# Readout by token tile inside the output projection of a two-block model, with weights in a ring of four

## The chip, the cores and the metric

One core of one Trainium2 chip. The time is the device time of one execution, in microseconds (us), as the median of several runs; the profile is of one more execution of the same program. The engines are PE (matmul), DVE and POOL (elementwise), ACT (activation functions, copies) and SP, which here only issues transfers (DMAs).

## The reference

A model of two blocks works on 1024 tokens of width 1024, in fp32. The second block and the experts of the first are untouched by the change. What matters is the first block's mixer, which joins two branches token by token and multiplies the result by `w_out`:

```python
def mlstm_readout(h, z, x_c, ml_norm, ml_skip):
    hf = h.transpose(0, 2, 1, 3)
    hn = hf * lax.rsqrt(jnp.mean(hf * hf, axis=-1, keepdims=True) + EPS)
    hn = hn.reshape(B, T, ML_INNER).astype(z.dtype) * ml_norm
    return jax.nn.sigmoid(z) * (hn + ml_skip * x_c)

def merge(y_mla, y_ml, g_mla, g_ml, w_out):
    return (jax.nn.sigmoid(g_mla) * y_mla + jax.nn.sigmoid(g_ml) * y_ml) @ w_out
...
        x = x + g1[:, None, :] * out_l
        h_l = modulate(rmsnorm(x, norm2[l]), sh2, sc2)
```

`y_mla` is what attention gives (8 heads of 128), `h` what the recurrent stage gives (4 heads of 256, both directions summed). After the projection come the norm of x, the router's logits and their softmax.

## The kernel before, in words

One program, laid out in stages one after the other. The arrays lie with 128 partitions in front; "tile" below is a token tile of 128 tokens, of which there are 8, and D is 1024, as 8 channel tiles of 128.

*Attention* (`attention`, L1236) runs over 8 heads and 8 query tiles. PE multiplies queries and keys, DVE finds the maximum and normalises the weights (L1631), PE turns them (L1489) and multiplies by the values; DVE copies the output into `yT` (L1664). POOL's part is `gate(head)`: x = xc · skip (L1385), x = x · s1 (L1388), and, once the head's eight tiles are out, y = y · sm (L1394) and y = y + x (L1396). `s1` is the sigmoid of z times that of the gate, `sm` the gate of attention. The order on POOL is fixed by the loop: the next head's L1385 stands behind this head's L1396. During head 1, DVE also has steps of the recurrent stage's gate rows to do ("gate-row chain"), put between the query tiles by an index n (L1690 to L1728).

*The recurrent stage* (`mlstm`, L1790) has 4 heads of 16 steps and leaves `hs` (tokens in the partitions).

*The readout* (`readout`, L2122) is a block of its own: the norm's factors (DVE, ACT L2160, DVE L2172), hs scaled by them (DVE's four even tiles at L2176, ACT's four odd ones at L2165), then for each channel tile t eight turns on PE (L2153), on DVE the product with the norm's weight and s1 (L2181), and the addition of yT, by POOL for even t (L2143) and by DVE for odd t (L2185). SP loads s1 (L2136), and in `merge_operands` all that the projection needs: w_out in one transfer of 4 MB (L2114), the router's weights (L2115) and four rows spread over the partitions (L2116 to L2119).

*The output projection* (`merge`, L2188) starts when that block has ended. Each operand is split in a high and a low part (w: ACT L2302, DVE L2332; tiles: ACT L2297, DVE L2326), and PE multiplies in three terms (L2243 to L2245), 48 products of 512 columns for a tile. When tile n is multiplied, DVE runs iteration n: h·g1 (L2362), the addition to x (L2364), the norm (L2366, L2368, L2369, L2370), the split of a later tile and the softmax of an earlier one. PE does logits and turns (`turn_rows`, L2260) of earlier tiles in the midst of tile n's products. POOL stores x and h2 (L2226, L2227); SP loads x of tile n+2 when tile n is stored (L2219), since there are two buffers. `program` (L3818) calls the stages.

## Time and profile before

| what | value |
|---|---|
| median of 3 runs | 3481.26 us (3480.83 to 3482.57) |
| the profiled execution | 3479.47 us |
| its span | 3477.7 us |
| PE busy | 3196.2 us (92%) |
| DVE, ACT, POOL busy | 1885.4, 1429.8, 664.7 us |
| recurrent stage | about 1201 to 1439 us of the span |
| readout | 1440.0 to 1468.3 |
| first product of the projection | 1471.90 |
| tiles 1 to 7 of the projection | 1484.8 to 1582.5 |

The span runs from the first instruction to the last of the profiled execution. All places ("at 1471.9") are microseconds from its start. A row of a timeline gives the start, the duration, the engine, the line of the kernel, the operation, what is written from what, and in brackets how long the engine had been idle and who released it. "PEclk" and the granted clock are the share of full speed that PE was given.

### The profile page before, as it was taken

Reading aid. Unit: us, or ns where it says so; the run is one execution under the profiler, and the core shown is the slowest. Engines: PE = TensorE matmul, PEld = TensorE weight load, DVE = VectorE, ACT = ScalarE, POOL = GpSimd, SP = SyncE. Lnnn points to the kernel's source line nnn. Section 1 sums busy time; section 2 is a strip of 40 time slices with the busy share of each in tenths; the row PEclk is TensorE's granted clock in tenths of the full one; section 3 lists DMA queues with packets and bytes.
Section 4 is the critical chain, followed back from the end, with each engine's and each line's share of the span. In section 5 each row is a group of like instructions: output and inputs, shape, how many; then the busy total and the mean of one; then the engine's idle time right before and its main releaser. Section 6 shows DMA issues by size and latency. Waiting matters only on the chain. (4 is left out here: it accounts for less than half of the span.)

```text
span 3477.7 us, 43030 instructions
## 1 busy us (share of the span) xinstructions
PE 3196.2 (92%) x17109; PEld 2585.9 (74%) x17109; DVE 1885.4 (54%) x2569; ACT 1429.8 (41%) x1981; POOL 664.7 (19%) x453
## 2 busy tenths in 40 slices
PE   7989999989999999793999999699998998999989
PEld 3867776778787777683878787588887776887767
DVE  4357875454434354656788888533516544153653
ACT  3222222433333344432777777441117534212740
POOL 2200001012111255301454555320000003000000
PEclk7999999999999999896999999899999998999999
DMA  6317655011000141325999999521101134111012
GB/s 203 118 53 235 197 189 174 24 32 45 25 27 24 60 119 60 134 99 200 362 376 388 378 389 375 185 77 50 34 19 36 49 103 172 59 43 45 13 73 85
DMA packets 245425, 463.38 MB, mean 133 GB/s; under 512 B 23647, under 2 KB 135384, under 8 KB 245228
## 3 DMA queue, kind: packets, MB, share of 16 engines
q1 hardware_dynamic: 227368, 401.70, 32.9%
q0 software_dynamic: 15264, 57.70, 4.9%
q8 instruction: 141, 2.31, 0.3%
q10 hardware_dynamic: 2596, 1.20, 0.1%
q14 instruction: 56, 0.46, 0.0%
HBM read 405.34 MB, written 55.22 MB: 132 GB/s over the span
## 5 line engine op out<-in xcount | busy, mean ns | idle before, releaser
L2660 DVE TENSOR_TENSOR exp_wl<-wts_raw,exp_wh 128x2048 fp32r<-128x2048 f32 x144 | 394.7, 2775 | 104.4 <-ACT exp_wh L2620 104.4
L2620 ACT ACTIVATE exp_wh<-wts_raw 128x2048 fp32r<-128x2048 f32 x192 | 368.1, 1919 | 194.9 <-PE exp_gate L2549 63.5
L2840 PE MATMUL pr_ps<-l_h_high,pr_wh 128*128 128x512 f32 (+1 forms) x896 | 335.5, 374 | 0.0
L2841 PE MATMUL pr_ps<-l_h_low,pr_wh 128*128 128x512 f32 (+1 forms) x896 | 329.7, 368 | 0.0
L2842 PE MATMUL pr_ps<-l_h_high,pr_wl 128*128 128x512 f32 (+1 forms) x896 | 329.1, 367 | 0.0
L2519 POOL TENSOR_TENSOR exp_wl<-wts_raw,exp_wh 128x2048 fp32r<-128x2048 f32 x48 | 228.6, 4763 | 264.9 <-ACT exp_wh L2620 264.9
L886 PE MATMUL in_ps<-iw_h_high,in_wh 128*128 128x512 f32 (+1 forms) x696 | 270.1, 388 | 0.0
L887 PE MATMUL in_ps<-iw_h_low,in_wh 128*128 128x512 f32 (+1 forms) x696 | 265.3, 381 | 0.0
L888 PE MATMUL in_ps<-iw_h_high,in_wl 128*128 128x512 f32 (+1 forms) x696 | 264.8, 381 | 0.0
L3014 DVE TENSOR_TENSOR pr_wl<-two_raw,pr_wh 128x512 fp32r<-128x512 f32 x84 | 57.7, 691 | 334.3 <-ACT pr_wh L2920 333.0
L1115 DVE SCALAR_TENSOR_TENSOR g_scratch<-g_scratch,g_c 128x512 f32<-128x512 f32 x240 | 181.6, 784 | 26.2 <-DVE g_scratch L1115 12.1
L2840 PEld LDWEIGHTS pr_ps<-l_h_high,pr_wh 128*128 128x128 f32 x896 | 169.7, 189 | 30.4 <-issue 2.4
L2841 PEld LDWEIGHTS pr_ps<-l_h_low,pr_wh 128*128 128x128 f32 x896 | 169.7, 189 | 29.9 <-issue 2.4
L2842 PEld LDWEIGHTS pr_ps<-l_h_high,pr_wl 128*128 128x128 f32 x896 | 169.3, 189 | 27.9
L1620 DVE TENSOR_REDUCE att_st<-att_sc 128x1 f32<-128x1280 f32 x64 | 95.4, 1491 | 170.5 <-PE att_sc L145 170.4
L886 PEld LDWEIGHTS in_ps<-iw_h_high,in_wh 128*128 128x128 f32 x696 | 133.3, 192 | 36.6 <-issue 12.6
L2920 ACT ACTIVATE pr_wh<-two_raw 128x512 fp32r<-128x512 f32 x88 | 55.3, 630 | 253.6 <-PE pr_ps L2842 253.6
L1578 ACT ACTIVATE att_pT<-att_tb 128x512 f32<-128x512 f32 x128 | 76.4, 597 | 199.2 <-PE att_tb L1489 199.2
L887 PEld LDWEIGHTS in_ps<-iw_h_low,in_wh 128*128 128x128 f32 x696 | 133.4, 192 | 24.5 <-issue 0.8
L888 PEld LDWEIGHTS in_ps<-iw_h_high,in_wl 128*128 128x128 f32 x696 | 132.9, 191 | 25.0
L1099 DVE TENSOR_TENSOR in_wl<-g_pre,in_wh 128x512 fp32r<-128x512 f32 x73 | 61.9, 860 | 126.0 <-ACT in_wh L985 120.3
L985 ACT ACTIVATE in_wh<-g_pre 128x512 fp32r<-128x512 f32 x76 | 47.8, 629 | 174.3 <-PE in_ps L888 174.3
(528 smaller groups left out, 7366.9 us busy)
## 6 DMA issues: line engine op xcount, KB each, us to landing
wts_raw<-in_w_e_gate SPq DMA_DIRECT2D x64, 1024.0 KB, 9.6
wts_raw<-in_w_e_up SPq DMA_DIRECT2D x64, 1024.0 KB, 9.1
wts_raw<-in_w_e_down SPq DMA_DIRECT2D x64, 1024.0 KB, 7.6
g_scratch<-in_w_mod SPq DMA_DIRECT2D x80, 512.0 KB, 4.6
two_raw<-in_w_in SPq DMA_DIRECT2D x84, 256.0 KB, 3.0
g_pre<-in_w_in SPq DMA_DIRECT2D x74, 256.0 KB, 4.5
mod_w<-in_w_mod SPq DMA_DIRECT2D x4, 2048.0 KB, 12.0
wo_w<-in_w_out SPq DMA_DIRECT2D x2, 4096.0 KB, 12.8
```

The source lines that it names most:

```text
L886: nc.tensor.matmul(out, wh[:, slot, k, :], hi, start=h == 0 and k == 0, stop=False)
L887: nc.tensor.matmul(out, wh[:, slot, k, :], lw, start=False, stop=False)
L888: mm = nc.tensor.matmul(out, wl[:, slot, k, :], hi, start=False, stop=h == 1 and k == KH - 1)
L1115: ins = dve.scalar_tensor_tensor(a, mw[:, u % QUARTERS, k, :], g.c2[:, blk, 2 * q + k, s:s + 1], bias[:] if q == 0 and k == 0 else a, ALU. ...
L1578: act.activation(pT[:, t % 2, t0:t0 + tn, :].rearrange("p t d -> p (t d)"), tb[:, b, 0:tn * P], ACT.Copy).then_inc(free[b], 1)
L1620: dve.tensor_reduce(st[:, t % 2, 0:1], sc[:, t % 2].rearrange("p b n -> p (b n)")[:, 0:N_ALL], AX.X, ALU.max).then_inc(maxed, 1)
L2519: pool.tensor_tensor(wl[:, POOL_SLOT], raw[:, m % RAW_RING], wh[:, POOL_SLOT].bitcast(F32), ALU.subtract).then_inc(low_pool, 1)
L2620: act.activation(wh[:, m % RING], raw[:, m % RAW_RING], ACT.Copy).then_inc(high, 1)
L2660: dve.tensor_tensor(wl[:, m % RING], raw[:, m % RAW_RING], wh[:, m % RING].bitcast(F32), ALU.subtract).then_inc(low, 1)
L2840: nc.tensor.matmul(out, wh[:, slot, k, :], hi, start=h == 0 and k == 0, stop=False)
L2841: nc.tensor.matmul(out, wh[:, slot, k, :], lw, start=False, stop=False)
L2842: mm = nc.tensor.matmul(out, wl[:, slot, k, :], hi, start=False, stop=h == 1 and k == KH - 1)
```

## The change

The readout as a block of its own is gone; its work is done tile by tile within the projection.

- In attention, POOL multiplies s1 by the norm's weight for each head (new L1396) and stores the result to memory (L1399); the gated y is stored too (L1408). `yT` is released after attention; the recurrent stage's first write into `hs` waits until y is stored.
- At the end of the recurrent stage's list of transfers SP loads, for tiles 0 and 1, y and s1 (`tile_operands`, new L2137, 8 pieces of 128 tokens to a partition), and the first four blocks of w_out (`out_weights`, L2142), which lies in a ring of four.
- In the projection ACT scales tile n (`scale`), PE turns it (`turn_hs`), DVE multiplies by s1 (`gate`, new L2368), POOL adds y (`add`), ACT and DVE split the sum. For tile 0 DVE and ACT share the work in halves, and DVE does the addition. `gate(n + 3)` stands in iteration n of DVE, behind the addition to x.
- SP's list: x of tile 0, g1, the last four blocks of w_out (each when an earlier one is split), a2, n2, b2, the router's weights, x of tile 1; then for n from 2 the operands of tile n, and x of tile n − 1.
- The gate-row chain of attention moves: the start rows from index 6 to 7, the scan from 8 to 9, beside the two steps that stood at 9, two copies from 9 to 10.

The diff, cut to its core:

```diff
@@ attention @@
-        GATE_IN, INPUT_IN, BACK, TOPS, BEGIN, COLT = 1, 2, 3, (4, 5), 7, (10, 11, 12, 13)
+        GATE_IN, INPUT_IN, BACK, TOPS, BEGIN, COLT = 1, 2, 3, (4, 5), 8, (10, 11, 12, 13)
...
                     pool.wait_ge(x_gated, head + 1)
+                    s = s1[:, j:j + 1, :]
+                    pool.tensor_tensor(s, s, g.pa[:, PA_MLN + head:PA_MLN + head + 1].rearrange("p (o n) -> p o n", o=1).to_broadcast(
+                        [P, 1, N_LAT]), ALU.mult).then_inc(s1_normed, 1)
+                    pool.wait_ge(s1_normed, head + 1)
+                    pool.dma_start(g.s1m_dram[head], s1[:, j, :]).then_inc(s1m_out[j], 16)
...
                         pool.tensor_tensor(y, y, x[:, :, cols], ALU.add).then_inc(y_gated, 1)
+                        pool.wait_ge(y_gated, head + n + 1)
+                        pool.dma_start(g.y_dram[head, :, cols], g.yT[:, head, cols]).then_inc(g.y_stored, 16)
...
-                    elif n == 6:
+                    elif n == 7:
...
-                    elif n == 8:
+                    elif n == 9:
                         step(dve.tensor_tensor_scan(m_max[:], gg[:], gg[:], ms[:], ALU.max, ALU.max))
...
-                    elif n == 9:
                         dve.tensor_scalar(qr[forth, G_WK, :], gg[forth, :], m_max[forth, P - 1:P], None, ALU.subtract)
...
+                    elif n == 10:
                         dve.tensor_copy(rowx[forth, 0, :], m_max[forth, :])
@@ mlstm, end of SP's list @@
+                for n in range(2):
+                    tile_operands(sp, g, n)
+                for k in range(W_RING):
+                    out_weights(sp, g, k)
@@ mlstm, ACT @@
+                    if gm == 0:
+                        act.wait_ge(g.y_stored, 16 * (HEADS - 1 + LAST_PIECES))
@@ @@
+W_RING = 4
+
+def tile_operands(sp, g, n):
+    cols = slice(n * P, (n + 1) * P)
+    for dst, src in ((g.ys, g.y_dram), (g.sm1, g.s1m_dram)):
+        sp.dma_start(dst[:, n % 2], src[:, :, cols].rearrange("k p n -> p k n")).then_inc(g.ys_in[n % 2], 16)
+
+def out_weights(sp, g, k):
+    sp.dma_start(g.w_out[:, k % W_RING], g.io["w_out"][k * P:(k + 1) * P, :]).then_inc(g.w_in[k % W_RING], 16)
@@ merge, SP @@
-                for n in range(LT):
+                def rows_in(n):
                     if n >= 2:
                         sp.wait_ge(stored[n % 2], 32 * (n // 2))
                     sp.dma_start(x[:, n % 2, :], io["x"][n * P:(n + 1) * P, :]).then_inc(x_in[n % 2], 16)
+                rows_in(0)
+                sp.dma_start(g1[:], spread(g.modrow[0, 2 * D:3 * D])).then_inc(g1_in, 16)
+                for k in range(W_RING, KD):
+                    sp.wait_ge(w_low, k - W_RING + 1)
+                    out_weights(sp, g, k)
...
+                rows_in(1)
+                for n in range(2, LT):
+                    if n == 2:
+                        sp.wait_ge(summed_halves, 2)
+                    else:
+                        sp.wait_ge(summed, n - 2)
+                    tile_operands(sp, g, n)
+                    if n >= 3:
+                        rows_in(n - 1)
+                rows_in(LT - 1)
@@ merge, POOL @@
+                def add(n):
+                    if n < LT:
+                        pool.wait_ge(gated, 2 * n + 2)
+                        pool.tensor_tensor(mt[:, n % 2], mt[:, n % 2], g.ys[:, n % 2], ALU.add).then_inc(summed, 1)
...
+                    add(n + 3)
                     pool.wait_ge(h2_done, n + 1)
@@ merge, PE @@
+                def turn_hs(n):
...
+                            pe.wait_ge(scaled, 2 * n + b + 1)
+                            if n:
+                                pe.wait_ge(gated, 2 * n)
...
-                        if k == 1 and n >= 2:
+                        if k == (6 if n == 0 else 0):
+                            turn_hs(n + 2)
+                        if k == 2 and n >= 2:
                             logits_of(n - 2)
@@ turn_rows @@
                     pe.wait_ge(h2t_done, 2 * n)
+                    pe.wait_ge(gated, 2 * min(n + 4, LT))
@@ merge, DVE @@
+                def gate(n):
+                    if n < LT:
+                        dve.wait_ge(g.ys_in[n % 2], 32 * (n // 2 + 1))
+                        dve.wait_ge(hs_turned, 2 * n + 2)
...
+                        dve.tensor_tensor(mt[:, n % 2], tp[:].rearrange("p b (k n) -> p (b k) n", k=4), g.sm1[:, n % 2],
+                                          ALU.mult).then_inc(gated, 2)
...
                     dve.tensor_tensor(x[:, j, :], x[:, j, :], h2[:, j, :], ALU.add).then_inc(x1_done, 1)
+                    gate(n + 3)
                     dve.wait_ge(squared, n + 1)
```

SP's list from the end of the recurrent stage on, before:

```order
L2136 DMA rdo_s<-g_s_dram 128x1024 x8
L2114 DMA mw_w_out<-in_w_out 128x8x1024
L2115 DMA mw_wr<-in_w_router 128x8x16
L2116 DMA mw_g<-g_modrow 128x1024
L2117 DMA mw_b<-g_modrow 128x1024
L2118 DMA mw_a<-g_modrow 128x1024
L2119 DMA mw_n<-in_norm 128x1024
L2132 UNCONDITIONAL_BRANCH
L2214 UNCONDITIONAL_BRANCH
L2219 DMA mrg_x<-in_x 128x1024 x8
```

and with the change, from the second group of w_out on (`g_ys` and `g_sm` are the operands y and s1 of a tile):

```order
L2142 DMA g_w_out<-in_w_out 128x1024 x4
L2190 DMA mrg_a<-g_modrow 128x1024
L2191 DMA mrg_n<-in_norm 128x1024
L2192 DMA mrg_b<-g_modrow 128x1024
L2193 DMA mrg_wr<-in_w_router 128x8x16
L2183 DMA mrg_x<-in_x 128x1024
L2137 DMA g_ys<-g_y_dram 128x8x128
L2137 DMA g_sm<-g_s1m_dram 128x8x128
L2137 DMA g_ys<-g_y_dram 128x8x128
L2137 DMA g_sm<-g_s1m_dram 128x8x128
L2183 DMA mrg_x<-in_x 128x1024
L2137 DMA g_ys<-g_y_dram 128x8x128
```

What was one list of loads is now a list in which two loads of operands follow each load of x, which itself waits for a store.

POOL in attention, at a head's boundary, before:

```order
L1394 TENSOR_TENSOR g_yT<-g_yT,att_sm 128x1024
L1396 TENSOR_TENSOR g_yT<-g_yT,att_xc 128x1024
L1385 TENSOR_TENSOR att_xc<-att_xc,g_pa 128x1024
L1388 TENSOR_TENSOR att_xc<-att_xc,att_s 128x1024
L1394 TENSOR_TENSOR g_yT<-g_yT,att_sm 128x1024
```

and with the change:

```order
L1404 TENSOR_TENSOR g_yT<-g_yT,att_sm 128x1024
L1406 TENSOR_TENSOR g_yT<-g_yT,att_xc 128x1024
L1408 DMA g_y_dram<-g_yT 128x1024
L1390 TENSOR_TENSOR att_xc<-att_xc,g_pa 128x1024
L1393 TENSOR_TENSOR att_xc<-att_xc,att_s 128x1024
L1396 TENSOR_TENSOR att_s<-att_s,g_pa 128x1024
L1399 DMA g_s1m_dram<-att_s 128x1024
L1404 TENSOR_TENSOR g_yT<-g_yT,att_sm 128x1024
```

A store stands now between the old head's work and the new one's, and a third product and a store behind these.

DVE in one iteration of the projection, before:

```order
L2362 TENSOR_TENSOR mrg_h<-mrg_acc,mw_g 128x1024
L2364 TENSOR_TENSOR mrg_x<-mrg_x,mrg_h 128x1024
L2366 TENSOR_SCALAR mrg_st<-mrg_st 128x1
L2368 RECIPROCAL mrg_st<-mrg_st 128x1
L2369 SCALAR_TENSOR_TENSOR mrg_h<-mrg_x,mrg_st,mw_a 128x1024
```

and with the change:

```order
L2431 TENSOR_TENSOR mrg_h<-mrg_acc,mrg_g 128x1024
L2433 TENSOR_TENSOR mrg_x<-mrg_x,mrg_h 128x1024
L2368 TENSOR_TENSOR mrg_mt<-mrg_tp,g_sm 128x1024
L2436 TENSOR_SCALAR mrg_st<-mrg_st 128x1
L2438 RECIPROCAL mrg_st<-mrg_st 128x1
L2439 SCALAR_TENSOR_TENSOR mrg_h<-mrg_x,mrg_st,mrg_a 128x1024
```

The gating of a later tile (L2368, from PSUM and the loaded s1) stands now ahead of this tile's norm.

## Rows read from the trace of the kernel before

**Rows 1.** The page: busy time, share of the span and instructions of each engine.
```profile
PE 3196.2 (92%) x17109; PEld 2585.9 (74%) x17109; DVE 1885.4 (54%) x2569; ACT 1429.8 (41%) x1981; POOL 664.7 (19%) x453
```

**Rows 2.** Busy time by stretch: window, engines, granted clock, DMA share, GB/s.
```profile
1201.20:1439.00 237.80, 227.96 (x1120) 180.53 (x1120) 111.80 (x304) 114.47 (x304) 114.69 (x177) 0.99 0.25 74
1440.00:1468.30 28.30, 12.15 (x64) 10.31 (x64) 23.54 (x18) 8.00 (x18) 9.44 (x5) 0.64 0.97 371
1471.90:1484.80 12.90, 12.89 (x49) 10.35 (x50) 10.08 (x9) 6.21 (x8) 0.00 (x0) 0.88 0.04 14
1484.80:1582.50 97.70, 97.70 (x501) 79.78 (x499) 48.69 (x77) 39.71 (x64) 7.45 (x14) 1.00 0.29 108
```

**Rows 3.** Timeline, DVE, output projection: start us, us, engine, line, operation, tiles, count [idle before].
```profile
1496.83 1.23 DVE L2362 TENSOR_TENSOR mrg_h<-mrg_acc,mw_g 128x1024 f32<-128x1024 f32 x1 [3.99 <-PE mrg_acc L2245]
...
1517.43 1.22 DVE L2370 TENSOR_TENSOR mrg_h<-mrg_h,mw_b 128x1024 f32<-128x1024 f32 x1
...
1525.07 1.23 DVE L2362 TENSOR_TENSOR mrg_h<-mrg_acc,mw_g 128x1024 f32<-128x1024 f32 x1 [3.96 <-PE mrg_acc L2245]
...
1530.48 1.28 DVE L2369 SCALAR_TENSOR_TENSOR mrg_h<-mrg_x,mrg_st,mw_a 128x1024 f32<-128x1024 f32 x1
...
1532.94 1.22 DVE L2326 TENSOR_TENSOR mrg_ml<-mw_hn,mrg_mh 128x1024 fp32r<-128x1024 f32 x1
...
1539.43 1.23 DVE L2362 TENSOR_TENSOR mrg_h<-mrg_acc,mw_g 128x1024 f32<-128x1024 f32 x1 [3.94 <-PE mrg_acc L2245]
...
1553.81 1.23 DVE L2362 TENSOR_TENSOR mrg_h<-mrg_acc,mw_g 128x1024 f32<-128x1024 f32 x1 [3.96 <-PE mrg_acc L2245]
```

**Rows 4.** Timeline, POOL, head 0's first product (columns as in rows 3).
```profile
606.59 1.89 POOL L1385 TENSOR_TENSOR att_xc<-att_xc,g_pa 128x1024 f32<-128x1024 f32 x1 [9.51 <-DMA att_s<-g_s_dram]
```

**Rows 5.** Timeline, POOL, second head boundary.
```profile
791.72 2.39 POOL L1394 TENSOR_TENSOR g_yT<-g_yT,att_sm 128x1024 f32<-128x1024 f32 x1 [78.34 <-DVE g_yT L1664]
...
799.10 2.38 POOL L1388 TENSOR_TENSOR att_xc<-att_xc,att_s 128x1024 f32<-128x1024 f32 x1
```

**Rows 6.** Timeline, POOL, output projection: issue of a store.
```profile
1533.32 0.53 POOL L2226 DMA_DIRECT2D g_x<-mrg_x  x1 [13.32 <-DVE mrg_h L2370]
```

**Rows 7.** Timeline, DVE, second head boundary: normalisation of the weights.
```profile
802.76 0.89 DVE L1631 TENSOR_SCALAR att_p<-att_p,att_st 128x1280 f32<-128x1280 f32 x1
```

**Rows 8.** Timeline, DVE, readout.
```profile
1441.95 4.63 DVE L2176 TENSOR_TENSOR g_hs<-g_hs,g_ss 128x1024 f32<-128x1024 f32 x4
...
1450.79 1.28 DVE L2181 SCALAR_TENSOR_TENSOR mw_hn<-rdo_tp,g_pa,rdo_s 128x1024 f32<-128x1024 f32 x1 [0.42 <-PE rdo_tp L2153]
1452.11 1.78 DVE L2185 TENSOR_TENSOR mw_hn<-mw_hn,g_yT 128x1024 f32<-128x1024 f32 x1
```

**Rows 9.** Timeline, POOL, readout.
```profile
1450.45 2.36 POOL L2143 TENSOR_TENSOR mw_hn<-mw_hn,g_yT 128x1024 f32<-128x1024 f32 x1 [12.73 <-DVE mw_hn L2181]
```

**Rows 10.** PE's waits between 690 and 720: waited for, us, times, longest.
```profile
PE att_tb L1489 <- DVE att_p L1631: 6.1, 1, 6.1
```

**Rows 11.** Timeline, ACT, readout and first weight splits.
```profile
1441.95 6.49 ACT L2165 ACTIVATE g_hs<-g_hs,g_ss 128x256 f32<-128x256 f32 x16 [0.42 <-DVE g_ss L2172]
...
1471.34 3.89 ACT L2302 ACTIVATE mrg_wh<-mw_w_out 128x1024 fp32r<-128x1024 f32 x4
```

**Rows 12.** Transfers issued between 1484 and 1560: count, KB each, us to landing.
```profile
g_h<-mrg_h POOLq DMA_DIRECT2D x5, 512.0 KB, 3.8
mrg_x<-in_x SPq DMA_DIRECT2D x5, 512.0 KB, 3.6
```

**Rows 13.** Stretches that move packets of 512 bytes (columns as in rows 2).
```profile
2286.10:2290.20 4.10, 3.92 (x32) 3.56 (x31) 2.77 (x9) 1.89 (x3) 2.36 (x1) 1.00 0.83 237
1206.70:1216.50 9.80, 9.73 (x59) 6.89 (x59) 4.15 (x6) 4.31 (x10) 1.85 (x4) 1.00 0.49 147
```

**Rows 14.** Timeline, SP's queue, output projection.
```profile
1523.25 0.33 SPq L2219 DMA_DIRECT2D mrg_x<-in_x  x1
```

**Rows 15.** PE's groups in one tile's period, 1525.0 to 1539.4: count | busy, mean ns.
```profile
L2260 PE MATMUL mrg_tp<-g_ident,mrg_h 128*128 128x128 f32 x8 | 1.0, 273 | 0.0
```

More of the change, by code:

```diff
@@ L1280, in attention @@
         sm_in = [ph.sem(f"sm_in{j}") for j in range(2)]
+        s1_normed, s1m_out = ph.sem("s1_normed"), [ph.sem(f"s1m_out{j}") for j in range(2)]
         names = ("cleared", "cat_done", "to_act", "act_step", "dve_step", "ends_done", "start_done", "pre_done", "wi_done",
@@ L1407, in _ @@
                     gate(head, head % 2, head == 0)
-                pool.wait_ge(y_gated, HEADS - 1 + len(PIECES))
+                for j in range(2):
+                    pool.wait_ge(s1m_out[j], 16 * (HEADS // 2))
             @block.tensor
@@ L2274, in turn_aff @@
                     nc.tensor.matmul(at[h:h + N_EXP, 0:P], pr[:, n % 2, :], g.ident[:], start=True, stop=True).then_inc(aff_t, 1)
+                for n in range(2):
+                    turn_hs(n)
                 for n in range(LT):
@@ L2291, in probabilities, with weight_high, scale @@
                                    accum_out=st[:, j, 5:6]).then_inc(exped, 1)
+                def weight_high(k):
+                    act.wait_ge(g.w_in[k % W_RING], 16 * (k // W_RING + 1))
+                    act.activation(wh[:, k], w[:, k % W_RING], ACT.Copy).then_inc(w_high, 1)
+                def scale(n, heads):
+                    if n < LT:
+                        for h in heads:
+                            cols = slice(h * DH, (h + 1) * DH)
+                            ins = act.activation(hs[:, n, cols], hs[:, n, cols], ACT.Copy, scale=ss[:, n, h:h + 1])
+                        ins.then_inc(scaled, len(heads) // 2)
                 def tile_high(n):
@@ L2311, in _ @@
                     act.activation(st[:, j, 2:3], st[:, j, 1:2], ACT.Sqrt).then_inc(root_done, 1)
+                    scale(n + 4, range(ML_HEADS))
                     if n:
@@ new lines, in _ @@
+                dve.wait_ge(g.ys_in[0], 32)
+                for b in range(2):
+                    four = slice(4 * b, 4 * b + 4)
+                    dve.wait_ge(hs_turned, b + 1)
+                    dve.tensor_tensor(mt[:, 0, four], tp[:, b].rearrange("p (k n) -> p k n", k=4), g.sm1[:, 0, four],
+                                      ALU.mult).then_inc(gated, 1)
+                    dve.wait_ge(gated, b + 1)
+                    dve.tensor_tensor(mt[:, 0, four], mt[:, 0, four], g.ys[:, 0, four], ALU.add).then_inc(summed_halves, 1)
@@ L2334, in _ @@
+                weight_low(0)
+                for b in range(2):
+                    four = slice(4 * b, 4 * b + 4)
+                    dve.wait_ge(m_high, b + 1)
+                    ins = dve.tensor_tensor(ml[:, 0, four], mt[:, 0, four], mh[:, 0, four].bitcast(F32), ALU.subtract)
+                    ins.then_inc(m_low, 1)
+                gate(1)
+                for k in range(1, KD):
+                    weight_low(k)
+                    if k == 5:
                         tile_low(1)
-                dve.wait_ge(loaded, 16 * 6)
+                gate(2)
@@ L3888, in program @@
                     g.ss = sb("ss", [P, LT, ML_HEADS], read, side="right")
-                    g.yT = sb("yT", [P, HEADS, N_LAT], read, side="right")
-                    attention(nc, g)
+                    g.y_stored = nc.alloc_semaphore("y_stored")
+                    with ExitStack() as heads:
+                        g.yT = sb("yT", [P, HEADS, N_LAT], heads, side="right")
+                        attention(nc, g)
                 with Phase(nc, "mli") as mli:
@@ L3893, in program @@
                     g.hs = sb("hs", [P, LT, D], read, side="right")
+                    g.ys, g.sm1 = (sb(n, [P, 2, KD, P], read, side="right") for n in ("ys", "sm1"))
+                    g.w_out = sb("w_out", [P, W_RING, D], read, side="right")
+                    g.w_in = [nc.alloc_semaphore(f"w_in{s}") for s in range(W_RING)]
+                    g.ys_in = [nc.alloc_semaphore(f"ys_in{j}") for j in range(2)]
                     mlstm(nc, g)
@@ L3907, in program @@
                     g.carry.sems = []
+                read.close()
             g.scattered = nc.alloc_semaphore("scattered")
```

156 lines of the change are left out of this document (65 added, 91 removed).

## Prediction

> **What bounds the kernel now.** The page's first part comes first: PE is busy 92% of the span [rows 1], so a change earns something only where PE idles, and costs where it makes PE idle. Busy time by stretch then shows where that is: in the 28.3 us of the readout PE works 12.15 us and the transfers are busy 0.97 of the time, while the seven later tiles of the output projection have PE busy for all of their 97.7 us [rows 2]. From the end of the recurrent stage (1440.0) to the first product (1471.9) there are 31.9 us, all that could be won here. Last, DVE's timeline gives the tile's pace: h·g1 starts at 1525.07 and 1539.43, so 14.37 us per tile, and DVE has idled 3.9 us before it [rows 3]. PE is the pace there, and DVE, POOL and the queue have room; what the change puts on them counts only if it exceeds that room.
>
> **Attention, POOL.** Each head gets a fifth POOL product (s1 by the norm's weight) and two POOL transfers. Alone, such a product takes 1.89 us [rows 4]. At a head boundary POOL's run is the old head's two operations and the new head's two, from 791.72 to 801.48 [rows 5]. Now come a transfer's issue (0.53) [rows 6] and the product, so that it ends near 803.9. DVE's normalisation runs at 802.76 to 803.65 [rows 7], and PE starts on its result at once. That DVE and POOL hold each other up is seen in the readout: an add of two SBUF tiles that starts in a POOL add (1450.45 to 1452.81) ends at 1453.89, 1.08 us after it, while the operation before, with a PSUM source, takes its usual 1.28 us [rows 8, 9]. So the normalisation waits, at least in part. I take 0.75 us a head for heads 2 to 7, 4.5 us; the bounds are nothing (the whole lies in PE's slack) and the full 1.9 a head, 11.4. For head 0 I take 1 us (0 to 1.9), and 0.55 for the last store's issue ahead of the barrier.
>
> The Trainium skill ("SBUF — State Buffer", section "SBUF: two separate sides") says that DVE, in its fast two-port form, also keeps GpSimd from writing the descriptors of GpSimd's own transfers. No row here shows it; by it the two issues per head would stretch, and I would put about 3.5 us more on attention as an estimate, a total near 3490.5.
>
> **Attention, gate rows.** At the first boundary PE waited 6.1 us for a normalisation [rows 10], since the gate-row steps of DVE fell beside POOL's run. The scan moves there by a tile, two copies move to the next. Of the four held-up steps two go away from this tile, but the scan and three short steps come in, and POOL's run is longer. I take −0.8 us, between −3 and +2. Attention: 4.5 + 1 + 0.55 − 0.8 = **+5.3** (−2.5 to +15).
>
> **Recurrent stage.** Eight transfers more stand at the end of SP's list, behind everything that this stage reads; the transfers are busy 0.25 of the time there [rows 2]. I cost them at nothing; without that cover they would cost nothing before 1440 either, only a late tile 0.
>
> **Start of the projection.** Before, DVE scales four tiles (4.63 us) and ACT four (6.49 us for 16, 0.41 each) ahead of any turning [rows 8, 11]. Now tile 0 alone is scaled, half on each: two pieces of ACT are 0.8 us, so 1442.7. Eight turns follow, about 2 us with PE just awake (0.64 was the mean granted clock here) [rows 2]; two halves of the gating and two of the adding at 0.64 each (half of 1.28), to 1446.8; the weight's and the tile's split by ACT and DVE, half a tile 0.5 and 0.6, to 1448.7. First product: 1448.7 against 1471.9, **23.2 us earlier**. Four of the weight blocks are there. Each of the others is issued when an earlier one is split, lands 3.6 us later [rows 12] and takes ACT's and DVE's split (0.97 and 1.22) [rows 3, 11]. With POOL's add of tile 1 (2.4) in the way of one split, the eighth is split at 1462.5; its six products (0.23 each, 1.4), the eight turns of tile 2 and a small wait put the end of tile 0 at 1465.1, against 1484.8 [rows 2]: **19.7 us ahead**.
>
> **The queue after that.** When the eighth block is issued (1456.5), SP hands out at once a2, n2, b2, the router's weights, x of tile 1 and both operands of tiles 2 and 3, some 4 MB. Operand rows are pieces of 512 bytes. For these I have two prices: 237 GB/s in a stretch of another layer with such packets, 147 for a row spread over the partitions [rows 13]. I take 250, since the first also contains the run-in and the tail: tile 2's operands land at 1469.2, tile 3's at 1473.4. DVE stands in order: gate(2), a2, h·g1, x, gate(3), then the norm. gate(3) so runs near 1475.3 to 1476.5, POOL's add(3) holds DVE's scale till 1479.0, and the norm of tile 0 is done at 1481.5. PE, which turns tile 3's rows of hs early in tile 1 and for that waits for gate(2) (1470.5), has done 36 more products (8.4 us: 48 take 11.2, the rest of a period going to logits and turns) by 1479.8, and would want the norm of tile 0 then. It gets it at 1481.5; tile 1 is multiplied at 1483.8 against 1496.8 [rows 3], 13 us ahead: 6.7 of the 19.7 are gone already.
>
> **The loop.** Now SP's order closes a ring which didn't exist: operands of tile n+4 are issued behind x of tile n+2, and this waits until tile n is stored; gate(n+4) stands on DVE in iteration n+1 ahead of the norm of tile n+1, whose store releases the next. One turn: from the norm's end (1518.65) to the issue of x (1523.25) 4.6 us [rows 3, 14], most of it the 3.8 us landing of the store [rows 12]; x and 1 MB of operands, 1.3 + 4.2 us of moving and 1.2 of landing, 6.7; gate 1.3; POOL's add 2.4 with DVE's scale held behind it, then scale 1.28 and add 1.22, 5.0. Sum **17.6 us**. PE's own pace becomes 14.37 + 0.87 = 15.24 with eight more turns, a little under the 1.0 us that the eight of L2260 take [rows 15]. So the ring is slower than PE, by 2.4 us a tile, for as long as there are operands to fetch: the norm of tile 4 is done at 1481.5 + 4 × 17.6 = 1551.9, tile 5 multiplied 2.4 later (its turns and last products) at 1554.3, against 1553.8 [rows 3]. The last two tiles have no gate and run as before. Projection: **+0.5 us**: what the start wins is given back tile by tile. Bounds: if the ring doesn't bind, 1483.8 less its own wait of 1.7 (or less 3) and PE's pace to the end give −10; with 147 GB/s, turns of 20.9 us and tile 0's norm at 1485.4 give +17.5.
>
> Here a rule of the Trainium skill speaks against the change too ("DMA: Bandwidth & Descriptors", section "Latency and other measured facts"): rows that lie 512 KiB apart are read at 207 GB/s. The eight pieces of a partition here lie so, head by head. No row shows it; by it 1 MB takes 5.1 us, a turn 0.9 more and the total about 3491 as an estimate.
>
> **Sum.** 5.3 + 0.5 = 5.8 us. The profiled execution took 3479.47 (span 3477.7), so 3485.3; it lies 1.8 under the median of 3481.26, and so the median to expect is **3487**. One can tell 0.2%, 7 us, from no change.
>
> **Rivals.**
> - *The ring as above binds*: 3480 to 3492, **3487**. Chance 0.42. For it: all its links but the operands' rate are rows.
> - *Operands come slowly*, as spread rows do (147 GB/s): 0.3 us more a turn, four turns, and the whole is slower by over 7: that is the case from about 230 GB/s down. At 147 it is 17.5 + 5.3, **3504**. Chance 0.18. Against: the 237 GB/s [rows 13] have the same packets with other addresses. By the Trainium skill's figure for that pitch (the page named above) the kernel would stand here as well.
> - *PE keeps the pace*: the store lands earlier, or the operands, so that a turn stays under 15.2 us. Then the projection gives −7 to −11, attention +5 or less: **3478**, to 3470 where POOL's product is covered as well. Chance 0.3. For it: DVE idles 3.9 us of each 14.4, POOL nearly all.
> - *Attention pays more*: each normalisation held for the whole product, 11 to 13 us: **3494**. Chance 0.1. The 6.1 us of the one stall [rows 10] shows that the kind exists; the product is 0.7 us old by the sum above when the normalisation comes, which speaks for less.
> - *The change doesn't do what it says* (the readout not beside the products) I give no chance: no barrier stands between them any more, as the order of DVE's instructions shows.
>
> **How the numbers follow.** Faster by over 7 us: half of the third case and a sixth of the first (attention free), 0.22. Slower: nearly all of the second, most of the fourth, 0.4 of the first, 0.40. The rest, 0.38, is no change. The range from 3470 to 3506 takes in the third case's best and the second's price; the likeliest case alone spans 3480 to 3492.
>
> **What would show it.** Right: the first product near 1454 (attention's 5 us later included), tile 0 multiplied 14 us earlier than before, then h·g1 every 17 to 18 us up to tile 5 with PE waiting in each tile for h2 or a gate whose own wait is for the operands; 14.4 afterwards; a normalisation of 1.5 us or more behind the second tile of each head. Wrong: a steady 15.2 (the third case), 20 or more (the second), or attention that ends as before. A loss in a stage that the change doesn't touch would make the whole reading wrong.

## The result, and the profile after

| | before | with the change |
|---|---|---|
| median, 7 runs each | 3481.26 us | 3492.58 us |
| lowest to highest | 3475.69 to 3485.09 | 3490.85 to 3499.01 |
| ratio, 95% interval | | 1.0039 (1.0029 to 1.0049) |
| profiled execution / span | 3479.47 / 3477.7 | 3499.01 / 3497.2 |

The change is 11.3 us slower by the medians, within the range that was given, 5.6 us over the predicted 3487. (The ratio is worked out from all runs; that of the medians is 1.0033.) The profiled execution of the change is the slowest of its seven, and 3.5 us of its excess arise behind the first block's projection, in code that the change doesn't touch. From the router's stage to the end it took 1876.9 us before and 1880.4 here, but also between 1876.9 and 1882.5 in the eleven kernels below, which all have this part unchanged, so the 3.5 us are no effect of the change. The stages below are read from this one execution, the sums from the medians.

The page, with the line of [rows 1]:

```profile
PE 3200.8 (92%) x17109; PEld 2584.0 (74%) x17109; DVE 1892.2 (54%) x2566; ACT 1435.9 (41%) x1996; POOL 698.0 (20%) x483
```

PE's share stays at 92%, of a longer span. Busy time by stretch, columns as in [rows 2]: the recurrent stage, the start up to the first product, tiles 0 and 1, tiles 2 to 5, tiles 6 and 7:

```profile
1208.50:1446.00 237.50, 226.40 (x1120) 179.58 (x1120) 111.72 (x304) 114.47 (x304) 114.95 (x178) 1.00 0.31 92
1447.50:1455.90 8.40, 4.07 (x16) 3.01 (x16) 5.99 (x10) 7.18 (x13) 0.49 (x1) 0.50 0.37 126
1455.90:1494.20 38.30, 29.36 (x121) 23.01 (x122) 25.45 (x20) 15.29 (x25) 10.07 (x5) 0.85 0.57 179
1494.20:1570.00 75.80, 64.77 (x328) 53.11 (x327) 40.18 (x51) 28.57 (x51) 13.86 (x12) 0.93 0.46 146
1570.00:1598.40 28.40, 28.40 (x152) 23.36 (x150) 13.52 (x23) 11.81 (x19) 2.11 (x4) 1.00 0.30 113
```

The recurrent stage takes what it took (227.96 us of PE's work before, 226.40 now). The first product comes 8.4 us after the stage begins, instead of 31.9. But where PE was busy for all of the seven later tiles, it now idles 11 of the 75.8 us in which h·g1 goes from tile 1 to tile 5, and its clock is 0.93 there. Only the last two tiles run as before. From the beginning of the stage to h·g1 of the last tile it was 142.5 us (1440.0 to 1582.55), and is 151.0 (1447.5 to 1598.45): **8.4 us longer**. Attention's end comes 7.4 us later (POOL's first operation of the recurrent stage, 1208.53 against 1201.09), from a beginning 0.84 us earlier: **8.3 us longer**. The two make 16.7 us, 5.4 more than the medians' 11.3: so much of what follows may belong to this execution alone.

DVE's timeline shows the pace. L2431 is h·g1 (L2362 before), L2368 the gate of the tile three on, L2439 and L2440 the norm:

```profile
1494.28 1.22 DVE L2431 TENSOR_TENSOR mrg_h<-mrg_acc,mrg_g 128x1024 f32<-128x1024 f32 x1 [1.52 <-PE mrg_acc L2251]
...
1512.50 1.23 DVE L2431 TENSOR_TENSOR mrg_h<-mrg_acc,mrg_g 128x1024 f32<-128x1024 f32 x1 [0.30 <-PE mrg_acc L2251]
...
1523.87 1.22 DVE L2368 TENSOR_TENSOR mrg_mt<-mrg_tp,g_sm 128x1024 f32<-128x1024 f32 x1 [8.88 <-DMA g_sm<-g_s1m_dram]
...
1525.62 2.98 DVE L2439 SCALAR_TENSOR_TENSOR mrg_h<-mrg_x,mrg_st,mrg_a 128x1024 f32<-128x1024 f32 x1
1528.64 1.22 DVE L2440 TENSOR_TENSOR mrg_h<-mrg_h,mrg_b 128x1024 f32<-128x1024 f32 x1
...
1534.48 1.23 DVE L2431 TENSOR_TENSOR mrg_h<-mrg_acc,mrg_g 128x1024 f32<-128x1024 f32 x1 [2.16 <-PE mrg_acc L2251]
...
1550.27 1.23 DVE L2431 TENSOR_TENSOR mrg_h<-mrg_acc,mrg_g 128x1024 f32<-128x1024 f32 x1
...
1570.09 1.23 DVE L2431 TENSOR_TENSOR mrg_h<-mrg_acc,mrg_g 128x1024 f32<-128x1024 f32 x1 [1.72 <-PE mrg_acc L2251]
```

h·g1 comes at 1494.28, 1512.50, 1534.48, 1550.27 and 1570.09, on average every 19.0 us, and the last two tiles 14.2 us apart, near the 14.37 of [rows 3]. In each of these four tiles DVE has sat 4.7 to 8.9 us ahead of the gate, for the operand `g_sm`. SP's list shows why this isn't simply a slow transfer:

```profile
1465.64 3.09 SPq L2183 DMA_DIRECT2D mrg_x<-in_x  x1
1469.07 1.56 SPq L2137 DMA_DIRECT2D g_ys<-g_y_dram  x1
1470.68 3.54 SPq L2137 DMA_DIRECT2D g_sm<-g_s1m_dram  x1
...
1534.52 0.35 SPq L2183 DMA_DIRECT2D mrg_x<-in_x  x1
1534.90 0.43 SPq L2137 DMA_DIRECT2D g_ys<-g_y_dram  x1
1535.38 0.58 SPq L2137 DMA_DIRECT2D g_sm<-g_s1m_dram  x1
```

The operands for the gate at 1541.65 were issued at 1534.90 and 1535.38, right behind x (1534.52), and x waited for the store of the norm that ended at 1529.86. The first three lines of the list are the start, which is taken up below. PE's waits (total, count, longest) name the other end, the turn of the rows (L2269) that waits for the norm (L2440), in three of the four slow tiles (1490 to 1571), and, once, ahead of them, that of tile 3's hs (L2234) that waits for gate(2) (1440 to 1620):

```profile
PE mrg_tp L2269 <- DVE mrg_h L2440: 11.0, 3, 4.6
...
PE mrg_tp L2234 <- DVE mrg_mt L2368: 7.4, 1, 7.4
```

A fourth wait for the norm, 6.0 us, comes behind the last tile's products and is not the ring's: nothing is left to multiply there, and the kernel before has it too, at 1590.56 (6.04 us).

### The profile page after: what moved, and what is told of

Read it like the earlier page. It is cut to its first block and busy times, and to the rows that moved or that the text cites. A ratio compares the mean times of both kernels' runs of the same rounds, so it can differ in the third digit from the quotient of the medians.

```text
span 3497.2 us, 43118 instructions
## 1 busy us (share of the span) xinstructions
PE 3200.8 (92%) x17109; PEld 2584.0 (74%) x17109; DVE 1892.2 (54%) x2566; ACT 1435.9 (41%) x1996; POOL 698.0 (20%) x483
## 5 line engine op out<-in xcount | busy, mean ns | idle before, releaser
L886 PEld LDWEIGHTS in_ps<-iw_h_high,in_wh 128*128 128x128 f32 x696 | 133.2, 191 | 36.7 <-issue 12.6
L888 PEld LDWEIGHTS in_ps<-iw_h_high,in_wl 128*128 128x128 f32 x696 | 132.7, 191 | 25.1
L1503 PE MATMUL att_tb<-g_ident,att_p 128*128 128x128 f32 x640 | 97.6, 282 | 26.9 <-DVE att_p L1645 26.6
```

The lines of the kernel that those rows point to most:

```text
L886: nc.tensor.matmul(out, wh[:, slot, k, :], hi, start=h == 0 and k == 0, stop=False)
L888: mm = nc.tensor.matmul(out, wl[:, slot, k, :], hi, start=False, stop=h == 1 and k == KH - 1)
L1503: mm = pe.transpose(tb[:, b, k * P:(k + 1) * P], p[:, t % 2, (t0 + k) * P:(t0 + k + 1) * P], g.ident[:])
```

## The experiments

Eleven kernels ran, each against the kernel before on the same chip. "Projection" below is the time from the last copies of the recurrent stage to the router's stage, against before, in the profiled executions; two kernels with the projection untouched gave 0 and +2.0, so about 2 us of it are nobody's.

| kernel | median, us | ratio (95%) | projection, us |
|---|---|---|---|
| the change | 3492.58 | 1.0039 (1.0029 to 1.0049) | +8.8 |
| operands first | 3479.58 | 0.9995 (0.9986 to 1.0004) | −6.9 |
| norm first | 3479.99 | 0.9998 (0.9989 to 1.0007) | −7.2 |
| gate rows back | 3491.57 | 1.0029 (1.0019 to 1.0040) | +6.1 |
| no product | 3484.76 | 1.0006 (0.9996 to 1.0015) | +8.7 |
| before, with the gate rows moved | 3479.97 | 0.9995 (0.9984 to 1.0006) | +2.0 |
| operands first, weight in the gate | 3473.46 | 0.9978 (0.9969 to 0.9987) | −5.9 |
| the same, early rows | 3469.28 | 0.9969 (0.9957 to 0.9981) | −10.3 |
| operands in tile order | 3492.99 | 1.0035 (1.0023 to 1.0046) | +3.5 |
| early rows, norm first | 3473.00 | 0.9977 (0.9968 to 0.9986) | −9.6 |
| early rows, gate rows back | 3466.07 | 0.9963 (0.9949 to 0.9976) | −10.4 |
| before, with the store of y | 3477.30 | 0.9992 (0.9983 to 1.0001) | 0.0 |

### The ring

**Operands first.** One edit in SP's list:

```diff
                     tile_operands(sp, g, n)
-                    if n >= 3:
-                        rows_in(n - 1)
-                rows_in(LT - 1)
+                    if n >= 5:
+                        rows_in(n - 3)
+                for n in range(LT - 3, LT):
+                    rows_in(n)
```

> The changed kernel, but SP issues the operands of tile n + 2 ahead of x of tile n, so they no longer stand behind a store. Ring theory (the turn store, x, operands, gate, norm sets the pace of tiles 1 to 5, 18.6 us in the profile of the change): the gate finds its operands there from tile 4 on, h·g1 comes every 15.2 to 15.6 us, the projection is 13 to 16 us shorter and the whole takes about 3478 us. Transfer theory (512-byte pieces are slow whatever the order): DVE's gate waits 5 us or more for its operands in every tile as before, the time stays at 3490 to 3494. Hold theory (POOL's add holds the scale of DVE for 1.7 us and with the gate makes DVE the pace): about 17 us a tile, 3485.

3479.58 us: 13.0 less than the change. DVE's timeline from tile 2 on (L2432 is h·g1, L2369 the gate), and PE over tiles 2 to 5:

```profile
1503.50 1.22 DVE L2432 TENSOR_TENSOR mrg_h<-mrg_acc,mrg_g 128x1024 f32<-128x1024 f32 x1 [3.83 <-PE mrg_acc L2252]
...
1505.90 1.22 DVE L2369 TENSOR_TENSOR mrg_mt<-mrg_tp,g_sm 128x1024 f32<-128x1024 f32 x1
...
1518.56 1.22 DVE L2432 TENSOR_TENSOR mrg_h<-mrg_acc,mrg_g 128x1024 f32<-128x1024 f32 x1 [4.18 <-PE mrg_acc L2252]
...
1533.62 1.23 DVE L2432 TENSOR_TENSOR mrg_h<-mrg_acc,mrg_g 128x1024 f32<-128x1024 f32 x1 [4.18 <-PE mrg_acc L2252]
```

```profile
1490.20:1550.00 59.80, 59.80 (x328) 50.07 (x327) 36.34 (x52) 29.26 (x51) 13.86 (x12) 1.00 0.46 157
```

The pace is 15.07 us, the gate follows the addition to x without a wait, and PE is busy for all of the 59.8 us at full clock. The transfers are the same in number and size, so the transfer theory falls; POOL's additions still stand where they stood, so the hold theory falls too. What set the pace was the order.

**Norm first.** SP's list stays; the gate goes behind the norm, POOL's addition behind its stores:

```diff
@@ DVE, iteration n @@
-                    gate(n + 3)
                     dve.wait_ge(squared, n + 1)
...
                     tile_low(n + 2)
+                    gate(n + 3)
@@ POOL @@
-                    add(n + 3)
                     pool.wait_ge(h2_done, n + 1)
...
+                    add(n + 3)
```

> The changed kernel, but the gate of tile n + 3 stands on DVE behind the norm of tile n and its split, and POOL issues the stores of tile n ahead of the addition; SP's list is that of the change. Ring theory: the store no longer hangs on the gate, so a turn is spread over two tiles; 15.2 to 15.8 us a tile, about 3478 to 3480 us. Hold theory: the same gain here, but not in the run with the operands first. Transfer theory: PE now waits for the gate where it turns rows, 18 us a tile, 3490.

3479.99 us, h·g1 every 15.07 us. The ring opens at another link with the same gain, as the ring theory has it and the hold theory doesn't (it wanted this gain here alone).

**Operands in tile order.** The ring left closed, its transfer made faster: y and the weighted s1 are stored as `[LT, P, KD, P]`, so that a tile's operands are whole rows of 4 KB.

```diff
-        sp.dma_start(dst[:, n % 2], src[:, :, cols].rearrange("k p n -> p k n")).then_inc(g.ys_in[n % 2], 16)
+        sp.dma_start(dst[:, n % 2], src[n]).then_inc(g.ys_in[n % 2], 16)
```

> The changed kernel, but y and the product of s1 lie in memory tile by tile, so that a tile's operands are read as 4 KB pieces (and written as 512-byte ones in attention). SP's order is that of the change, so the ring stands. If the pieces of 512 bytes slow the ring, each turn loses what the operands' landing loses (7.4 us from x's issue to the gate now, about 5.4 at 380 GB/s), four turns and the start: 3480 to 3485. If the size of the pieces plays no part, the turn stays at 18.6 and the time at 3491 to 3494. The stores in attention may cost 0 to 2 us.

3492.99 us: no gain in sum, which speaks for the second guess, but the profile says more. The rate while operands move, in the change and then here:

```profile
1498.60:1502.60 4.00, 4.00 (x27) 3.58 (x26) 0.00 (x0) 0.00 (x0) 0.00 (x0) 1.00 1.05 297
...
1537.00:1541.00 4.00, 4.00 (x26) 3.51 (x24) 0.00 (x0) 2.44 (x3) 0.00 (x0) 1.00 1.11 304
```

```profile
1499.00:1502.40 3.40, 3.40 (x24) 3.11 (x24) 0.00 (x0) 0.00 (x0) 0.00 (x0) 1.00 0.90 359
```

From x's issue to the gate it is 6.8 us on average over four tiles (7.4 in the change), a turn 17.9 instead of 18.6, and the projection comes out 5.3 us shorter. Attention took it back in this profile: from its beginning to its end it is 11.9 us over before, against 8.3. Two parts of that can be seen. PE's waits for the normalised weights are 29.1 us, against 26.6 in the change, now that the stores are cut in 512-byte pieces and their issue on POOL takes 0.95 us and not 0.58 for s1. And PE's first 24 products of attention, ahead of any store, took 12.24 us instead of 10.54, at a granted clock of 0.86 instead of 1.00, which is no effect of the layout. That a faster transfer shortens the turn is so seen in the profile only; the medians don't show it.

### Attention

**No product.** The product of s1 by the norm's weight is left out, s1 stored as it is:

```diff
-                    pool.tensor_tensor(s, s, g.pa[:, PA_MLN + head:PA_MLN + head + 1].rearrange("p (o n) -> p o n", o=1).to_broadcast(
-                        [P, 1, N_LAT]), ALU.mult).then_inc(s1_normed, 1)
-                    pool.wait_ge(s1_normed, head + 1)
```

> The changed kernel without the product of s1 by the norm's weight in attention (s1 itself is stored, so the norm's weight is left out of the result). Product theory: attention, which is 8.3 us longer with the change (7.4 at its end, from a start 0.9 us earlier), falls by 5 to 7 us, head 0's 2.5 and the 1.4 us at the low clock behind it included. Rival: the two transfers POOL issues per head and their waits cost most of it; then it falls by under 3.

3484.76 us, 7.8 less than the change by the medians (0.0033 by the ratios, which is 11 us). **Gate rows back** puts the chain of the changed kernel at its old places:

> The changed kernel with the gate-row chain at the places it had before. By the prediction's term (the move gains 0.8 us) the time is 0 to 2 us longer. Rival: the move costs, since the scan and the difference behind it now run beside POOL (2.33 and 2.15 us in the profile of the change instead of 0.48 and 0.16): 1 to 3 us shorter, with PE's longest wait in attention back from 7.1 to near 6.

3491.57 us, 1.0 less, which the intervals don't tell from nothing. **Before, with the gate rows moved** makes the same edit the other way round in the kernel before:

> The kernel before with the move of the gate-row chain and nothing else. By the boundary of the run without the product (85.0 us from head 0's to head 1's gated y, 87.4 before) the move gains 2 to 3 us where POOL's run is short: 3478 to 3479.5 us. By the prediction's term 0.8 us: about 3480.5. If it costs, as the change with the chain moved back (1 us shorter) hints: 3482 to 3483.

3479.97 us, 1.9 less than the runs of before beside it (3481.89), with an interval that takes in no change. These times alone settle nothing on the chain. PE's waits for the normalised weights, summed over attention (count, longest), do. Before:

```profile
PE att_tb L1489 <- DVE att_p L1631: 21.7, 7, 6.1
```

The change; the change without the product; the change with the gate rows back:

```profile
PE att_tb L1503 <- DVE att_p L1645: 26.6, 13, 7.1
```

```profile
PE att_tb L1499 <- DVE att_p L1641: 22.7, 7, 7.1
```

```profile
PE att_tb L1503 <- DVE att_p L1645: 22.0, 13, 3.4
```

Before with the gate rows moved:

```profile
PE att_tb L1489 <- DVE att_p L1631: 22.2, 7, 6.6
```

So the product costs 3.9 us here (26.6 against 22.7), in six further waits: one normalisation in each head from 2 on takes 1.66 or 1.67 us instead of 0.89, beside POOL's product, as this one beside the product that ends at 807.52:

```profile
806.55 1.66 DVE L1645 TENSOR_SCALAR att_p<-att_p,att_st 128x1280 f32<-128x1280 f32 x1
```

The chain's move costs 0.5 us alone (22.2 against 21.7), but 4.6 in the changed kernel (26.6 against 22.0). Then something else in the change must have taken 3.5 us away: with neither product nor move 18 would be left, less than before. The one part left is the store of y, which stands between two POOL operations. That was tried by itself.

**Before, with the store of y:**

```diff
                         pool.tensor_tensor(y, y, x[:, :, cols], ALU.add).then_inc(y_gated, 1)
+                        pool.wait_ge(y_gated, head + n + 1)
+                        pool.dma_start(g.y_dram[head, :, cols], g.yT[:, head, cols]).then_inc(y_stored, 16)
```

> The kernel before with POOL's store of the gated y in attention and nothing else of the change (the store goes to memory that nothing reads, and attention waits for its landing at the end). Theory: the gap that the store's issue puts between POOL's operations lets the gate-row steps of DVE through, so PE's longest wait at the first boundary falls from 6.1 to about 2.6 and the boundary from 87.4 to 83 to 84 us; the wait at the end costs 2 to 3 us, and the time is 0 to 2 us shorter. If the gap plays no part, the wait stays at 6 or grows, and the time is 2 to 4 us longer.

3477.30 us, 4.3 under the runs of before beside it (3481.57), the interval just reaching no change. The waits:

```profile
PE att_tb L1492 <- DVE att_p L1634: 18.2, 7, 3.4
```

The place is the first head boundary. Before, PE waited 6.1 us there [rows 10], and 2.6 with the store. First DVE of the kernel before, its last two gate-row steps at this place, and POOL beside them:

```profile
709.24 1.81 DVE L1724 COPY att_rowx<-att_m_max 64x128 f32<-64x128 f32 x1
711.06 2.41 DVE L1725 COPY att_rowx<-att_m_max 64x128 f32<-64x128 f32 x1
```

```profile
706.75 2.37 POOL L1396 TENSOR_TENSOR g_yT<-g_yT,att_xc 128x1024 f32<-128x1024 f32 x1
709.07 1.90 POOL L1385 TENSOR_TENSOR att_xc<-att_xc,g_pa 128x1024 f32<-128x1024 f32 x1
```

and with the store, the same two steps and POOL:

```profile
712.74 0.22 DVE L1727 COPY att_rowx<-att_m_max 64x128 f32<-64x128 f32 x1
712.97 0.22 DVE L1728 COPY att_rowx<-att_m_max 64x128 f32<-64x128 f32 x1
```

```profile
710.26 2.36 POOL L1397 TENSOR_TENSOR g_yT<-g_yT,att_xc 128x1024 f32<-128x1024 f32 x1
712.92 0.58 POOL L1399 DMA_DIRECT2D g_y_dram<-g_yT  x1 [0.30 <-POOL g_yT L1397]
713.53 1.90 POOL L1386 TENSOR_TENSOR att_xc<-att_xc,g_pa 128x1024 f32<-128x1024 f32 x1
```

Before, POOL's operations follow each other within 0.1 us, and DVE gets one instruction in for each: its two copies of 0.22 us take 1.81 and 2.41, each ending as POOL's operation does. With the store, POOL waits and issues for 0.9 us (712.62 to 713.53), and in this gap both copies run. The work added on POOL makes the boundary, from head 0's gated y to head 1's, shorter: 82.0 us against 87.4. Of these 5.4 us 3.5 are the wait; the rest goes with the granted clock, which was 0.93 in the last 51.7 us of this stretch before and 0.97 at the same place with the store. In the change, with the gate rows moved, the copies are gone from this place, and the scan and the difference (0.48 and 0.16 us alone) stand in it instead, ahead of the gap, and take 2.33 and 2.15 us. Two short steps pass in the gap, and the two that stood here before now wait behind POOL's next two operations (2.38 and 2.40 us).

### Versions that go further

**Operands first, weight in the gate.** Eight operations of 128 tokens, from PSUM, take the weight as their scalar, so attention has neither the product nor the store of s1:

```diff
-                        dve.tensor_tensor(mt[:, n % 2], tp[:].rearrange("p b (k n) -> p (b k) n", k=4), g.sm1[:, n % 2],
-                                          ALU.mult).then_inc(gated, 2)
+                        for k in range(KD):
+                            ins = dve.scalar_tensor_tensor(mt[:, n % 2, k], tp[:, k // 4, (k % 4) * P:(k % 4 + 1) * P],
+                                                           g.pa[:, PA_MLN + k:PA_MLN + k + 1], g.sm1[:, n % 2, k], ALU.mult, ALU.mult)
+                        ins.then_inc(gated, 2)
```

> The run with the operands first, and the norm's weight applied in DVE's gate (eight operations of 128 tokens from PSUM instead of one), so that attention has neither the product nor the store of s1. Product theory: attention gives back its 7 to 8 us, the gate costs 1 to 2 us at the start and nothing later, since DVE idles about 4 us per tile: 3471 to 3474 us. Rival: the longer gates hold the norm up and PE waits in every tile, 16 us or more a tile: 3477 or more.

3473.46 us. The gate grows from 1.22 to 2.15 us, and h·g1 still comes every 15.06 us.

**The same, early rows.** SP's start in another order:

```diff
+                sp.dma_start(a2[:], spread(g.modrow[0, 4 * D:5 * D])).then_inc(loaded, 16)
...
                 for k in range(W_RING, KD):
                     sp.wait_ge(w_low, k - W_RING + 1)
                     out_weights(sp, g, k)
+                    if k == W_RING + 1:
+                        sp.wait_ge(summed_halves, 2)
+                        tile_operands(sp, g, 2)
-                sp.dma_start(a2[:], spread(g.modrow[0, 4 * D:5 * D])).then_inc(loaded, 16)
```

> The kernel of the previous run, with SP's list of the projection's start in another order: a2, n2, b2 and the router's weights behind g1, the operands of tile 2 between the sixth and seventh block of w_out. If PE's 7 us at the turn of tile 3 and its 6 us for the norm of tile 0 are the late loads and nothing else, most of them goes and the time falls by another 7 to 11 us, to 3462 to 3466. If the queue was full anyway and the blocks of w_out come later for it, PE waits for their splits instead: less than 3 us.

3469.28 us: 4.2 less, where 7 to 11 were hoped for. The hope rested on a misread wait: the 6 us are not tile 0's norm but the last tile's, behind the projection's last products, in the kernel before (first line) as here (last line). What the run before it had to lose was 4.1 us at the turn of tile 3 and 0.4 for the norm of tile 0; the first is gone, the second has become 1.8:

```profile
1590.56 1.97 PE L2260 MATMUL mrg_tp<-g_ident,mrg_h 128*128 128x128 f32 x8 [6.04 <-DVE mrg_h L2370]
```

```profile
1479.13 1.09 PE L2262 MATMUL mrg_tp<-g_ident,mrg_h 128*128 128x128 f32 x8 [1.83 <-DVE mrg_h L2437]
...
1577.72 1.97 PE L2262 MATMUL mrg_tp<-g_ident,mrg_h 128*128 128x128 f32 x8 [6.04 <-DVE mrg_h L2437]
```

**Early rows, norm first** adds the edit of norm first:

> The kernel with the early rows, and in each iteration of DVE the norm and the split ahead of the gate of tile n + 3, with POOL's stores ahead of its addition. In the run with the early rows PE still waited 6.0 us for the norm of tile 0, which stood behind a gate of 2.15 us and a held scale. Theory: this place goes, 3 to 5 us less, 3464.5 to 3466.5. Rival: PE turns rows only when the gate has read the banks, so it waits as long for the gate behind the norm as for the norm behind the gate: within 1.5 us of 3469.3.

3473.00 us: 3.7 more, a miss for the time of either guess. The 6.0 us again are the last tile's. The 1.8 us that tile 0's norm cost are gone, and the same turn now waits 2.6 us for the gate, as the rival has it:

```profile
1482.59 1.06 PE L2262 MATMUL mrg_tp<-g_ident,mrg_h 128*128 128x128 f32 x8 [2.62 <-DVE mrg_mt L2362]
```

The projection is 0.7 us longer; the rest of the 3.7 lies in stages that the edit doesn't touch, and the two intervals overlap.

**Early rows, gate rows back:**

> The kernel with the early rows, and the gate-row chain of attention at the places it had before. If the move gains 2 to 3 us where POOL has no product (as the kernel before with the move alone hints), the time is 2 to 3 us longer than 3469.3. If the place plays no part, it is the same within 1.5 us; if the move costs, shorter.

3466.07 us, 0.9963 (0.9949 to 0.9976) of before: the fastest of all, 14.1 us under the runs of before beside it (3480.20) and 26.5 under the change. PE waits 18.1 us for normalised weights here, 22.7 with the chain moved: the 4.6 of the move again, and the 18 that the sum above left for a kernel with neither product nor move; from the run with the chain moved (3469.28) the times alone don't separate it.

## Why the prediction was right, and where it was not

**The direction and the ring were right.** That the projection loses from tile 1 to tile 5 what it wins at the start, by a ring through store, x, operands, gate and norm, is shown by opening it at two links: 13.0 and 12.6 us by the medians, 15.7 and 16.0 in the projection. The start came as written: the first product at 1455.94, that is 8.4 us after the stage began, where 8.7 was forecast, and tile 0 multiplied at 1472.6, 25.1 us after it, as forecast. PE's pace without the ring is 15.07 where 15.24 was forecast.

**The projection's +0.5 us was +8.4.** Three terms were too small.

- *The queue after the eighth block.* "Hands out at once" failed: the issues of x of tile 1 and of the first operands took 3.1, 1.6 and 3.5 us, so tile 2's operands were asked for at 1469.1 to 1474.2, and gate(2) ran at 1480.0 and not, with the stage's later beginning, at 1476.7. The norm of tile 0 was done at 1491.6, 2.7 us late. The transfers did not stand still meanwhile: from 1463.6 to 1480 they were busy 0.92 of the time and moved 288 GB/s, 4.7 MB, where by the forecast 3.2 MB came ahead of tile 2's operands; the last blocks of w_out and tile 3's operands moved in the same time. Whether the slow issues or the further bytes made the delay, no run tells apart.
- *A turn of 17.6 was 18.6.* From the norm's end to x's issue 4.65 us in three turns, as forecast, but 6.65 in one, where a store took 5.8 us to land; from x's issue to the gate 7.4 instead of 6.7 (its 1.6 MB take about 5.4 us at the 285 to 304 GB/s measured there, an estimate, so 2.0 are left where the prediction put 1.2 for the landing, without a row); from the gate to the norm's end 6.0 for 6.3. Four turns: 3.9 us.
- *The last turn's end.* From the norm of tile 4 to tile 5's end it took 4.2 us and not 2.4, since PE, which had idled 2.9 us, came back at the half level of its clock, 1.2 GHz, for most of this:

```profile
1566.00:1570.00 4.00, 4.00 (x15) 3.53 (x16) 1.87 (x6) 1.34 (x4) 1.10 (x2) 0.57 0.64 258
```

That makes 2.7 + 3.9 + 1.8 = 8.4. Up to tile 5 the projection is 8.8 us behind, where 0.5 was forecast, and the last two tiles, 14.2 us each, win 0.4 of it back.

Two bounds of the prediction don't come out of their own figures, and nothing hangs on them: at 147 GB/s a turn is 20.5 us and not 20.9, and without the ring the projection comes to −10.7 and not −10.

**The operands' rate was not the cause.** I had taken 250 GB/s between 147 and 237 or more; it was 285 to 304. The transfers are quick; landing, the wait for the store and the order made the turn. The Trainium skill's figure ("DMA: Bandwidth & Descriptors", section "Latency and other measured facts") of 207 GB/s is given for copies between HBM tensors in which the rows of neighbouring partitions, 16 KiB each, lie 512 KiB apart. That is another case than this one, where only the eight 512-byte pieces within a partition lie so and neighbouring partitions 4 KiB apart; it moved 285 to 304 GB/s, and the figure should not have been used for it.

**Attention's +5.3 us was +8.3 in the profile.** By waits for the normalised weights it is 4.9: the product 3.9 where 4.5 was forecast; the chain 4.6 where −0.8 was, outside the bounds of −3 to +2; and the store −3.5, where I had costed nothing and looked only at the 0.53 us that it takes. Two errors of opposite sign hid each other, and that the total comes near the forecast is luck: the two runs with the ring opened, less what their projections gain, leave 5.3 and 6.0 us for attention by the medians, as an estimate. The step that failed is "of the four held-up steps two go away": it counted the steps at this place and not the gaps between POOL's operations through which they go. Head 0 paid 2.5 us up to its first maximum, where 1 was taken. DVE's two long steps of the rotation take 2.09 and 1.23 us before, and here:

```profile
609.04 3.13 DVE L1664 TENSOR_TENSOR g_pre<-g_pre 128x1024 f32<-128x1024 f32 x1
612.29 2.72 DVE L1666 TENSOR_TENSOR g_pre<-g_pre 128x1024 f32<-128x1024 f32 x1
```

```profile
611.17 2.75 POOL L1396 TENSOR_TENSOR att_s<-att_s,g_pa 128x1024 f32<-128x1024 f32 x1
```

The second is held 1.5 us as POOL's product comes behind. The 1.0 us of the first is not the product's: three kernels without it (gate rows moved, weight in the gate, store of y) have 3.14, 3.28 and 3.28 us there, by where POOL's two earlier operations fall beside it. And 1.4 us more were lost as PE, after 2.8 us of idling, ran the next 3.1 us at half its clock; before, it ran at full clock there after the same wait:

```profile
628.00:631.20 3.20, 0.52 (x5) 0.31 (x3) 2.58 (x4) 1.84 (x3) 0.00 (x0) 0.95 0.48 191
631.20:634.30 3.10, 3.02 (x9) 2.57 (x10) 0.03 (x1) 1.08 (x3) 0.00 (x0) 0.50 0.00 0
```

With the 4.9 us of waits these make 8.8, half a microsecond more than was measured, and all but the waits vary from one execution to the next: three kernels with the same attention (the change, operands first, norm first) needed 567.65, 565.84 and 564.25 us of PE's busy time for it, and took 8.3, 5.0 and 3.6 us longer than before, with waits of 26.6, 26.5 and 26.5 us. Of the 7.8 us that a median loses by the product the waits show 3.9 and head 0 1.5; the rest may be the clock, but how much that adds on average was not measured apart.

**A second rule.** I gave 3.5 us as an estimate by the Trainium skill ("SBUF — State Buffer", section "SBUF: two separate sides") for transfers that POOL issues beside DVE. No run shows it: the issues in attention took 0.57 to 0.64 us where 0.53 was the row, the stores of s1 landed in 2.9 to 3.1 us, and the store of y alone made the kernel no slower.

## What to carry to other kernels

Where one engine issues transfers in order, a load that waits for a store holds up every load behind it: write down, for each load in a list, what it waits for, and go round until you are back at it. The sum of such a turn, not the busy share of any engine, sets the pace; compare it with the bounding engine's own, and where it is longer look first for a place where two entries can change places (13 us here, by a few lines). And what two engines take from each other at a lock depends on the gaps between the holder's operations, so cost a step that is moved to such a place against the timeline of the holder.

## What the runs showed of the hardware that was not expected

A store issued by POOL made DVE faster. Small DVE steps (64 to 128 partitions by up to 128), 0.16 to 0.48 us alone, can last as long as the POOL operation beside them (1.8 to 2.4 us) when POOL's follow closely, one for one; with a gap of 0.9 us in POOL's row two of them passed in 0.45 us. And PE often came back from a wait at half its clock, 1.2 GHz, but not each time: in attention before at 0.50 of full clock over the next 3 us after waits of 2.43 (three times), 3.4 and 6.1 us, but at 1.00 after one of 2.77; with the change at 0.50 after 2.76 in that same place, at 1.00 after 3.83, and in the projection at 1.00 after 3.46 and at 0.50 after 4.64. In the two places taken apart this cost 1.4 and 1.8 us beyond the wait itself, and the same attention differs by up to 4.7 us between three profiles.
